# Value parts on VectorE, bank copies one by one, and one projection step on the other side of a stage boundary, in a streaming encoder layer

### What does this kernel compute?

```python
h = rms_norm(x, lw['norm1_g']) * (1.0 + sc1) + sh1
rq, rk, rv, rg, dq, dk, dv, gates = jnp.split(h @ lw['w_in'], split_at, axis=-1)
# branch A: 4 heads of retention, chunkwise for the prompt, one block on a given state for each sample
#   o = intra(q k^T * decay, v) + cross(q, state) * q_decay
#   state' = state * gamma^L + (k * k_decay)^T v
ret_o = rms_norm(ret_o).reshape(B, L, RET_W_V) * jax.nn.silu(rg)
# branch B: 8 heads of differential attention
dq = rope(rms_norm(dq), pos); dk = rope(rms_norm(dk), pos)
a = softmax(map 0) - lam * softmax(map 1);  diff_o = rms_norm(a @ v_all) * (1.0 - lam_init)
gate_ret, gate_diff = jnp.split(jax.nn.sigmoid(gates), 2, axis=-1)
merged = gate_ret * (ret_o @ lw['w_br_ret']) + gate_diff * (diff_o @ lw['w_br_diff'])
x = x + gt1 * (merged @ lw['w_out'])
h2 = rms_norm(x, lw['norm2_g']) * (1.0 + sc2) + sh2
x = x + gt2 * hierarchical_moe(h2, ...)   # top-1 group, top-2 of its experts, 16 experts of 512
```

### Which lines change?

Six edits. (1) `v4_hi` and `v4_lo` are made by VectorE from PSUM, and ScalarE's copy of that bank waits for both; SyncE sends the high part ahead of the low one. (2) k-step 7 of DQ0 is issued at the start of stage D, and the load of K0's piece 3 waits for it. (3) In K1 the root and the rotations stand at other m. (4) The first half's `o_variance` at s=197 moves to s=201. (5) ScalarE copies bank t of a finished group at the step after its last matmul. (6) GD1 is copied plain, and both halves of the gates get their sigmoid at BR0, m=6 to 10.

```diff
             def spread_vk(h):
-                sp.wait_ge(v4_split, h + 1)
                 for q in range(4):
+                    if q % 2 == 0:
+                        sp.wait_ge(v4_split, 2 * h + q // 2 + 1)
                     sp.dma_start(vk_home[q, :, :, 0:RDV], (v4_hi, v4_lo)[q // 2][:].bitcast(F32)).then_inc(vk_out, 16)
...
                     if name[0] == "G" and name[1] != "R" and p == 2:
-                        bank_taken(pool, f"V{h}", NP_T)
-                        pool.tensor_tensor(v4_lo[:], v[:, NP_T], v4_hi[:].bitcast(F32), ALU.subtract).then_inc(v4_split, 1)
                         job_done(pool, "T", h, NP_T - 1)
...
                 for t in range(NT):
                     bank_done(act, f"V{h}", t)
-                    ins = act.activation(v[:, t], pj[t][:], ACT.Copy)
                     if t == NP_T:
-                        if h:
-                            act.wait_ge(vk_out, 128 * h)
-                        ins = act.activation(v4_hi[:], pj[t][:], ACT.Copy)
-                    ins.then_inc(pj_free[t], 1)
+                        act.wait_ge(v4_split, 2 * h + 2)
+                    act.activation(v[:, t], pj[t][:], ACT.Copy).then_inc(pj_free[t], 1)
...
+            def split_v4(h):
+                bank_done(dve, f"V{h}", NP_T)
+                if h:
+                    dve.wait_ge(vk_out, 128 * h)
+                dve.tensor_copy(v4_hi[:], pj[NP_T][:]).then_inc(v4_split, 1)
+                dve.wait_ge(v4_split, 2 * h + 1)
+                dve.tensor_tensor(v4_lo[:], pj[NP_T][:], v4_hi[:].bitcast(F32), ALU.subtract).then_inc(v4_split, 1)
...
                 u += 1
+                split_v4(h)
                 for j in (4, 0, 1, 2, 3):
                     decay(h, j)
...
-                parts = [("", range(KT))] if name[:2] != "BR" else [("a", range(4)), ("b", range(4))]
+                parts = [("", range(KT - (name == "DQ0")))] if name[:2] != "BR" else [("a", range(4)), ("b", range(4))]
...
-                                       k == 0, k == ks[-1])
+                                       k == 0, k == ks[-1] and name != "DQ0")
...
-            load_piece("K0", 3)
             sp.dma_start(rope[:], io["rope_diff"]).then_inc(rope_in, 16)
...
             sp.dma_start(ms_in[:], io["mask_s"]).then_inc(mask_in, 16)
+            sp.wait_ge(q0_done, NT)
+            load_piece("K0", 3)
             sp.dma_start(io["acc_ret_d"], acc[:]).then_inc(spilled, 16)
...
-            def take_rows(i, a):
-                if i and a:
+            def take_rows(i, a, t):
+                if i and a and t == 0:
                     act.wait_ge(krow_out, 32)
-                for t in range(NT):
-                    if (i, a) != (0, 0):
-                        bank_done(act, "QK"[a] + str(i), t)
-                    act.activation(rows[a][:, t], pj[t][:], ACT.Copy).then_inc(pj_free[t], 1)
+                if (i, a) == (0, 0):
+                    act.wait_ge(q0_done, t + 1)
+                else:
+                    bank_done(act, "QK"[a] + str(i), t)
+                act.activation(rows[a][:, t], pj[t][:], ACT.Copy).then_inc(pj_free[t], 1)
...
-            take_rows(0, 0)
+            for t in range(NT):
+                take_rows(0, 0, t)
             for s in range(STEPS * len(DIFF_GROUPS)):
                 name, m = place(s)
-                if m == 0:
-                    if name == "V0":
-                        take_rows(0, 1)
...
-                    elif name == "BR0":
-                        take("GD1", lambda t: sg[:, t, W:], ACT.Sigmoid)
+                t = (s + NT - 1) % STEPS
+                if s >= STEPS - NT + 1 and t < NT:
+                    take_tile(DIFF_GROUPS[(s + NT - 1) // STEPS - 1], t)
                 if name == "BR0" and 6 <= m < 6 + NT:
                     bank_taken(act, "GD0", m - 6)
-                    act.activation(sg[:, m - 6, 0:W], sg[:, m - 6, 0:W], ACT.Sigmoid).then_inc(gate_done, 1)
-                if m == 2:
+                    bank_taken(act, "GD1", m - 6)
+                    act.activation(sg[:, m - 6], sg[:, m - 6], ACT.Sigmoid).then_inc(gate_done, 1)
+                if m == (5 if name == "K0" else 2):
                     split_hi(name, 3)
...
+                turns = (9, 13, 14, 16, 18) if name == "K1" else (7, 9, 11, 13, 15)
...
-                    if half.s_valued(s - 4) == DEC_B // 2 - 1:
+                    if half.s_valued(s - (4 if i else 8)) == DEC_B // 2 - 1:
                         o_variance(i, slice(U if i else 0, U + 4))
...
-                    if m == NT + 1:
+                    if m == (NT + 2 if name == "K1" else NT + 1):
                         head_root(*norm)
...
-                    elif 7 <= m <= 15 and m % 2:
-                        rotate(*norm, (m - 7) // 2)
-                if m == 3:
+                    elif m in turns:
+                        rotate(*norm, turns.index(m))
+                if m == (6 if name == "K0" else 3):
                     low_part(name, 3)
...
                 bank_done(dve, "BR1", t)
-                bank_taken(dve, "GD1", t)
+                dve.wait_ge(gate_done, t + 1)
...
+            for t in range(NT):
+                s = slice(t * P, (t + 1) * P)
+                mm3(pe, pj[t][:], K.hT_hi[:, KT - 1, s], K.hT_lo[:, KT - 1, s], hi[:, 3, 1], lo[:, 3, 1], False, True).then_inc(q0_done, 1)
             for g, name in enumerate(DIFF_GROUPS[:-1]):
```

More of the change, by code:

```diff
@@ L1919, in phase_d @@
         shifted, exp_done, assigned, pos_done = map(sem, ("shifted", "exp_done", "assigned", "pos_done"))
-        counted, total_done, gate_done = sem("counted"), sem("total_done"), sem("gate_done")
+        counted, total_done, gate_done, q0_done = sem("counted"), sem("total_done"), sem("gate_done"), sem("q0_done")
         moe = Experts(nc, io, K, ctx, pj + B)
@@ L2157, in square_rows, with take, take_tile @@
                 act.activation(tmp[:, t % 2], rows[a][:, t], ACT.Square).then_inc(squared, 1)
-            def take(name, dst, func):
-                for t in range(NT):
-                    bank_done(act, name, t)
-                    act.activation(dst(t), pj[t][:], func).then_inc(pj_free[t], 1)
+            def take(name, t, dst):
+                bank_done(act, name, t)
+                act.activation(dst[:, t], pj[t][:], ACT.Copy).then_inc(pj_free[t], 1)
+            def take_tile(name, t):
+                if name == "K0":
+                    take_rows(0, 1, t)
+                elif name == "V0":
+                    take("V0", t, v0)
+                elif name == "Q1":
+                    take_rows(1, 0, t)
+                elif name == "K1":
+                    take_rows(1, 1, t)
+                elif name == "V1":
+                    if t == 0:
+                        act.wait_ge(spilled, 16)
+                    take("V1", t, v1)
+                elif name == "GD0":
+                    take("GD0", t, sg[:, :, 0:W])
+                elif name == "GD1":
+                    take("GD1", t, sg[:, :, W:])
             def take_T(i, a, t):
@@ L2221, in take_O @@
                                    src.rearrange("p (j h c) -> p h j c", h=HH, c=32), ACT.Copy).then_inc(oT_hi_done, 1)
-            take_rows(0, 0)
+            for t in range(NT):
+                take_rows(0, 0, t)
             for s in range(STEPS * len(DIFF_GROUPS)):
                 name, m = place(s)
-                if m == 0:
-                    if name == "V0":
-                        take_rows(0, 1)
-                    elif name == "Q1":
-                        take("V0", lambda t: v0[:, t], ACT.Copy)
-                    elif name == "K1":
-                        take_rows(1, 0)
-                    elif name == "V1":
-                        take_rows(1, 1)
-                    elif name == "GD0":
-                        act.wait_ge(spilled, 16)
-                        take("V1", lambda t: v1[:, t], ACT.Copy)
-                    elif name == "GD1":
-                        take("GD0", lambda t: sg[:, t, 0:W], ACT.Copy)
-                    elif name == "BR0":
-                        take("GD1", lambda t: sg[:, t, W:], ACT.Sigmoid)
+                t = (s + NT - 1) % STEPS
+                if s >= STEPS - NT + 1 and t < NT:
+                    take_tile(DIFF_GROUPS[(s + NT - 1) // STEPS - 1], t)
                 if name == "BR0" and 6 <= m < 6 + NT:
                     bank_taken(act, "GD0", m - 6)
-                    act.activation(sg[:, m - 6, 0:W], sg[:, m - 6, 0:W], ACT.Sigmoid).then_inc(gate_done, 1)
-                if m == 2:
+                    bank_taken(act, "GD1", m - 6)
+                    act.activation(sg[:, m - 6], sg[:, m - 6], ACT.Sigmoid).then_inc(gate_done, 1)
+                if m == (5 if name == "K0" else 2):
                     split_hi(name, 3)
```

### Where does the old version spend its time?

One profiled execution on the slowest core, in us unless ns is written; L12 is line 12 of the kernel. 1 busy time (PEld: TensorE's weight loads), 2 busy tenths in 40 slices (PEclk: granted clock), 3 DMA queues, 4 the chain that ended last, 5 costly groups with the idle time before them and its releaser, 6 DMA issues.

```text
span 1539.0 us, 21817 instructions
## 1 busy us (share of the span) xinstructions
PE 1500.1 (97%) x7974; PEld 1138.3 (74%) x7974; DVE 817.4 (53%) x1440; ACT 649.4 (42%) x1073; POOL 295.8 (19%) x177
## 2 busy tenths in 40 slices
PE   8999999999999999999999899999999999999998
PEld 6775777577757775778787676766778988887885
DVE  4332441244124312321676867745356699998998
ACT  5323211331133113312445454544323288887883
POOL 2342134223422242233100000000131100001004
PEclk9999999999999999999999999999999999999999
DMA  9555455545544654432441254134761599999996
GB/s 346 180 146 167 161 182 144 169 161 192 140 161 162 203 140 152 151 96 83 170 135 44 72 169 158 42 124 151 249 197 55 180 354 403 401 390 383 402 395 236
DMA packets 150222, 301.90 MB, mean 196 GB/s; under 512 B 16555, under 2 KB 44379, under 8 KB 149989
## 3 DMA queue, kind: packets, MB, share of 16 engines
q1 hardware_dynamic: 146310, 290.01, 55.4%
q0 software_dynamic: 3808, 10.49, 1.9%
HBM read 257.84 MB, written 45.77 MB: 197 GB/s over the span
## 4 chain that ended last, share of the span: by engine, by line
PE 44%; DMA 3%; DVE 3%; issue 1%; ACT 1%; POOL 0%; DVEq 0%; ACTq 0%; SPq 0%; POOLq 0%
PE pj L93 11%; PE pj L95 11%; PE pj L94 11%; DMA m_raw<-w 2%; PE d_B L2679 1%; PE d_B L2698 1%; PE d_B L2706 1%; PE d_B L2740 1%; DMA d_kc<-cache_diff_k 1%; PE d_B L2688 1%; PE d_B L2667 1%; PE d_B L2846 1%; PE d_B L2717 1%; PE d_B L1717 0%; DMA ring_raw<-w_out 0%
## 5 line engine op out<-in xcount | busy, mean ns | idle before, releaser
L93 PE MATMUL pj<-ring_hi,hT_hi 128*128 128x512 f32 x880 | 369.4, 420 | 5.2 <-ACT d_q_rows L2148 2.4
L95 PE MATMUL pj<-ring_hi,hT_lo 128*128 128x512 f32 x880 | 346.0, 393 | 0.0
L94 PE MATMUL pj<-ring_lo,hT_hi 128*128 128x512 f32 x880 | 345.3, 392 | 0.0
L511 POOL TENSOR_TENSOR ring_lo<-ring_raw,ring_hi 128x1024 fp32r<-128x1024 f32 x79 | 190.3, 2411 | 499.4 <-ACT ring_hi L585 499.3
L585 ACT ACTIVATE ring_hi<-ring_raw 128x1024 fp32r<-128x1024 f32 x79 | 83.3, 1057 | 366.3 <-DMA ring_raw<-w_in 354.4
L1577 DVE TENSOR_TENSOR m_lo<-m_raw,m_hi 128x1024 fp32r<-128x1024 f32 x188 | 222.1, 1222 | 18.0 <-ACT m_hi L1483 16.7
L93 PEld LDWEIGHTS pj<-ring_hi,hT_hi 128*128 128x128 f32 x880 | 166.8, 189 | 48.8 <-issue 15.0
L1483 ACT ACTIVATE m_hi<-m_raw 128x1024 fp32r<-128x1024 f32 x188 | 192.5, 1058 | 22.2 <-DMA m_raw<-w 19.3
L95 PEld LDWEIGHTS pj<-ring_hi,hT_lo 128*128 128x128 f32 x880 | 165.9, 189 | 36.9
L94 PEld LDWEIGHTS pj<-ring_lo,hT_hi 128*128 128x128 f32 x880 | 167.0, 190 | 28.5 <-issue 1.0
L782 DVE SCALAR_TENSOR_TENSOR r_S<-r_S,g,r_sm 128x512 f32<-128x512 f32 x64 | 45.0, 745 | 136.2 <-PE r_sm L1031 136.2
(11 more groups left out here) (386 smaller groups left out, 2406.3 us busy)
## 6 DMA issues: line engine op xcount, KB each, us to landing
m_raw<-w SPq DMA_DIRECT2D x188, 512.0 KB, 10.1
ring_raw<-w_in SPq DMA_DIRECT2D x72, 512.0 KB, 3.7
r_S<-state_ret SPq DMA_DIRECT2D x64, 256.0 KB, 4.6
r_ada_raw<-w_ada SPq DMA_DIRECT2D x16, 1024.0 KB, 7.0
o_state_s<-r_S SPq DMA_DIRECT2D x64, 256.0 KB, 4.3
a_raw<-w_ada SPq DMA_DIRECT2D x8, 1024.0 KB, 12.6
ring_raw<-w_in SPq DMA_DIRECT2D x32, 256.0 KB, 3.4
ring_raw<-w_br_ret SPq DMA_DIRECT2D x16, 512.0 KB, 4.1
```

Of the source, the lines that this page charges most:

```text
L93: pe.matmul(out, s_hi, m_hi, start=start, stop=False)
L94: pe.matmul(out, s_hi, m_lo, start=False, stop=False)
L95: return pe.matmul(out, s_lo, m_hi, start=False, stop=stop)
L511: pool.tensor_tensor(lo[:, p], raw[:, p], hi[:, p].bitcast(F32), ALU.subtract).then_inc(lo_done, 1)
```

### How fast was the old version?

| | us |
|---|---|
| median of 3 runs | 1539.61 (1538.69 to 1540.84) |
| the profiled execution | 1540.82 |
| its span, first to last instruction | 1539.0 |
| TensorE busy | 1500.1 |
| VectorE busy | 817.4 |
| ScalarE busy | 649.4 |
| GpSimd busy | 295.8 |
| mean granted TensorE clock | 0.996 |

### What was expected?

TensorE, busy 1500.1 of 1539.0 us, bounds the kernel, so only its waits and slow clock stretches pay. Gains of 15.7 less 2.75 lost give net -12.95, predicted median 1526.7, range 1521.5 to 1533.

### Did it help?

New time over old: 0.9934, so faster.

The changed kernel takes 1530.11 us (median of 5 runs, 1526.94 to 1530.57) beside 1539.61 (1537.99 to 1540.84, 5 runs): ratio 0.9934, 95% interval 0.9922 to 0.9946, or 8 to 12 us less. The forecast was 1526.7 and its range 1521.5 to 1533.0. The times of the rivals A (1529.9) and D (1529.7) lie nearer to the measured one than the forecast does, so the time by itself does not decide between them; the trace has to. The profiled execution took 1530.11 (span 1527.8) beside 1540.82 (span 1539.0): 10.7 less, where 12.95 were forecast for it.

What follows compares the result with a forecast made beforehand.

Steps and rivals of the forecast that it cites:

- A: Rival: the slow clock stretches stay, at other waits; +3.2, so 1529.9; chance 17%.
- D: Rival in the retention heads: value parts don't come earlier because writes are limited by bytes; 1529.7; chance 8%.
- Value parts: Sample rows in the retention heads: first send 1.75 earlier, both TensorE waits on the DMA go; gain 3.0, bounds 0 to 3.5.
- The moved step: Stage boundary: GpSimd's subtraction sets the opening, so the step's matmuls come on top; loss 2.75, bounds 2.3 to 3.4.
- C: Rival at the boundary: the join waits less for GpSimd, so the moved step covers it; 1523.3; chance 8%.
- Rotations: K1: less VectorE work ahead of `take_o`, so its waits fall to 2.0; gain 4.2, bounds 0 to 6.2.
- the walk: Stepping through VectorE's queue in K1: waits of 0.6, 0.9 and 0.5 us left, 2.0 in all.
- `o_variance`: V1's end: 2.3 of wait goes, 0.5 comes back at s=203; gain 1.8, bounds 0 to 2.3.
- Bank copies: Starts of GD1 and BR0: waits on bank 0's copy go, gaining 2.1 and 1.4; the sigmoid at BR0 costs 0.
- Clock: V1 and GD1: their two slow stretches go with the waits, 1.6 each; gain 3.2, bounds 0 to 3.2.

Runs made afterwards that it cites:

- open_early: Changed kernel with the high and low parts of DK0's piece 2 made after the boundary by ScalarE and GpSimd; 1524.51 us, ratio 0.9905.
- cache_first: Changed kernel with four SyncE weight loads issued one step later, behind the load of cached keys due then; 1530.82 us, ratio 0.9949.
- late_split: Changed kernel with the four weight loads moved as in cache_first and those pieces' high and low parts made two steps later; 1529.53 us, ratio 0.9942.
- turns_late: Changed kernel with the K1 rotations at m = 14, 15, 16, 17, 19 instead of 9, 13, 14, 16, 18; 1528.28 us, ratio 0.9932.
- step_back: Changed kernel with DQ0's last k-step put back ahead of the boundary; 1525.34 us, ratio 0.9911.
- both_back: Changed kernel with DQ0's last k-step put back and both parts of DK0's piece 2 made behind the boundary; 1524.80 us, ratio 0.9909.
- best_all: both_back with the later K1 rotations of turns_late and the later weight loads and splits of late_split; 1522.59 us, ratio 0.9890.
- step_alone: Kernel before with only DQ0's last k-step issued after the boundary and K0's piece 3 loaded after it; 1542.32 us, ratio 1.0023.
- values_alone: Kernel before with only the sample value parts made by VectorE and the high part sent first; 1536.40 us, ratio 0.9982.
- copies_alone: Kernel before with only banks copied one by one, GD1 plain and both gates' sigmoid at BR0; 1534.26 us, ratio 0.9967.
- variance_alone: Kernel before with only the first half's output root moved from s=197 to s=201; 1537.61 us, ratio 0.9988.
- turns_alone: Kernel before with only the root and rotations in K1 moved to m = 7, 9, 13, 14, 16, 18; 1536.42 us, ratio 0.9981.

### Why the prediction came out as it did

The time lay in the range and the main mechanisms are there in the trace. Two terms of the sum were too large, though (rotations and clock), and one wait was not in it. The range was wide enough for A and D as well, so lying in it proves little by itself; what follows goes term by term.

**Value parts, 3.0.** Right in mechanism and size: 3.2 in stage R, 2.8 by itself. The high part is sent as soon as it exists. From the first projection to DQ0's k-step 6 the nine kernels with this part take 694.7 to 696.0, the five without it 697.9 to 698.9. So D, "limited by bytes", is out.

**The moved step, 2.75 lost.** Right: +2.2 in the trace of the change, +2.9 by itself, and 2.5, without the clock, come back when it is undone. That GpSimd's subtraction sets the boundary was read from one row, and open_early showed it by taking it away. C is out. (The small loads ahead of K0's piece 3 are eleven, not twelve, and it went out at 736.48; that load cost nothing, as forecast.) The price was understated on one side: the clock. I put "0 change". With the step behind the boundary all six profiles have a slow stretch there, and in four of them it is 6.8 long; with the step ahead of it three of eight have one, of 3.4. The clocks of all executions, not the profiled ones alone, say the same: in cache_first, late_split and turns_late 15 of 17 have a mean granted clock of 0.997, while in step_back, open_early, both_back and best_all all 19 have 0.998 or more.

**Rotations, 4.2: the term that was mis-sized.** 3.0 in the change, 2.9 by itself. Of the 3.1 on `take_o` 0.6 are those of the moved root, in GD0. In K1 2.5 are left in three waits, 3.0 with 0.16 for each, instead of 2.0. The waits are where the walk put them, at s=138, 142 and 150, with 0.7, 1.1 and 1.2 instead of 0.6, 0.9 and 0.5. The third is the step that failed: a rotation of 2.7 and a low part of 1.2 stand ahead of `take_o` in a row. In turns_late, which takes the rotation away, TensorE's transposes there (873.62) wait for nothing.

**`o_variance`, 1.8.** Right: 2.3 went, and 0.62 is waited for at s=203 (0.8 with the 0.16), where I took 0.5.

**Bank copies, 2.1 and 1.4.** Right; no wait on d_sg is left, and the table load is hidden:
```profile
1066.63 0.19 ACT L2217 ACTIVATION_READ_ACCUMULATOR d_junk<-d_o 128x1 f32 x1
1066.83 1.28 ACT L2257 ACT_TABLE_LOAD   x1
1068.13 1.06 ACT L2257 ACTIVATE d_sg<-d_sg 128x1024 f32<-128x1024 f32 x1
```
The Trainium skill (ScalarE: Activation LUTs, What ACT_TABLE_LOAD costs) adds a drain as long again to such a load. The trace does not agree: the load starts 0.01 behind the instruction ahead of it, and the sigmoid 1.30 after the load's start.

**Clock, 3.2: too large, and the reason too simple.** In the whole change the two stretches did go, as forecast, and A is out for its trace. But the reason given, that each stretch goes with its wait, does not hold. In the profiles with parts alone they move about: behind the same wait in K1 (2.6 to 2.7) there is none in the kernel before and one with the copies alone; behind the same boundary there is one in the kernel before and none with the copies or the variance alone. Part of this may be chance from one execution to the next, since only one of each kernel was profiled and the mean granted clock of the kernel before ran from 0.994 to 0.999 over its executions. What holds in all fourteen profiles: past the boundary, in K1 to GD1, slow stretches were absent only in the kernels in which no wait of 1.9 us or more was left there.

A stretch also cost less than the 1.6 that I took for each. V1 takes 59.4 with its stretch and 58.1 to 58.3 without it (step_alone, values_alone, copies_alone, where its wait stayed), so a stretch costs about 1.2 there. In GD1 it is about 1.5 once the waits for cached keys are taken off. In K1 it cost nothing: with a stretch (step_alone, values_alone, copies_alone, variance_alone) K1 takes 56.7 to 56.9, without one 56.8 in the kernel before. There the later waits on `take_o` shrank by as much, since VectorE sets the pace. So the term is about 2.7.

**What I had not put down.** The cached keys: 3.2 of waits in five, where the earlier trace rows leave them out and the kernel before has 1.4 in two. Why they grew is not shown. With 0.16 for each wait that is 2.3, more than the 1.75 by which the forecast missed the profiled span. By the medians the miss is 3.4; the medians of the kernel before alone moved between 1538.17 and 1540.22 from one series of runs to the next. The experiments don't settle how much of these waits is order and how much chance: with all or all but one of the parts the same order of loads gave 1.3 to 3.2, with one part alone 0.7 to 2.2.

### What carries over to other kernels?

At a join of engines, look for the last engine to arrive. Work moved from ahead of it to behind it is free only if its engine was the last; here the mover was TensorE and the last was GpSimd, and either putting the step back or taking GpSimd's work out gave 3.5 to 5.6 us, both together no more. With GpSimd's work gone a third one, SyncE with a store in flight, was the last. A stretch at the slow clock costs its full price only where TensorE sets the pace. When a DMA wait is moved, look at who waits for the load that now goes second: its consumer stands in a queue too. Do each part of a bundle alone: five of the six edits carried this one, and one was a loss that the total hid.

### What did the runs show of the hardware?

- The join of all engines, with this kernel's clearing of semaphores in it, takes 1.26 to 1.28 us from the last arrival to the first instruction behind it, with GpSimd as the last (733.55 to 734.83 in the kernel before) and with TensorE (731.87 to 733.13 in both_back). Behind the landing that SyncE waited for in open_early it took 1.4.
- Idle of TensorE of 1.9 to 2.4 us at that place was followed by a slow stretch (1.2 GHz) of 3.4 in three profiles (before, values_alone, turns_alone) and by none in five (copies_alone, variance_alone, step_back, both_back, best_all). Idle of 4.9 to 5.2 was followed by one each time, of 3.4 in one profile (the changed kernel) and of 6.8 in four. In open_early 2.1 of idle was followed by one, too. The Trainium skill (TensorE: Matmul & The Clock Gate, HAM oscillation) ties the slow clock to longer idle than this; by these rows idle of about 2 us can be followed by it as well, but need not be.
- Between 700 and 1500 all slow stretches of the fourteen profiles come with a wait of 1.9 us or more just ahead. Of the 24 waits of 1.9 to 2.7 there, 13 were followed by one; of the seven of 1.5 to 1.8 none was.
- Seven of these stretches lie further on in the single-part kernels (858.5 to 1001.8) and lasted 3.4 each, like the three of the kernel before.
